# Routing in halves, roots on GpSimd, later y and overflow table, and unread products in TensorE's waits

### What does this kernel compute?

```python
def rmsnorm(x, g):
    return x * rsqrt(mean(x * x, -1) + 1e-6) * g
def swiglu(h, w1, w3, w2):
    return (silu(h @ w1) * (h @ w3)) @ w2
def moe_ffn(h, router, we1, we3, we2):           # 8 experts, 1024 -> 3584 -> 1024
    top_vals, top_idx = top_k(h @ router, 2)
    top_w = softmax(top_vals)
    combine = sum(one_hot(top_idx, 8) * top_w[..., None], -2)
    return sum(combine[..., e:e+1] * swiglu(h, we1[e], we3[e], we2[e]) for e in range(8))
for layer in range(2):
    x = x + token_mixer(rmsnorm(x, norm1[layer]), ...)   # convolutions and gates, six projections
    h = rmsnorm(x, norm2[layer])
    x = x + (swiglu(h, w1, w3, w2) if layer == 0 else moe_ffn(h, router, we1, we3, we2))
out = rmsnorm(x, final_norm)
```

### What was edited?

It touches four stretches. At the start, products of `ones` that nobody reads stand in TensorE's waits. In the routing, tile 1's residual, gain, squares and transposes go in halves, the roots of this norm move from VectorE to GpSimd, `transposed_lo` goes ahead of the first ranking, selection and counts are fp32r, slots are learnt from one fp32r product of four columns (the weight as a high and a low part), and unread products stand in the waits. Between experts, ScalarE splits one more unit before it weights y. At the end, the overflow table is made in the last fixed expert and the first expert waits only for `over`; the last expert's y, scatter, add, squares and stores go in halves, and the final norm's tile 1 is multiplied by GpSimd, VectorE and ScalarE. The roots on VectorE take the two tiles in turns. The diff, cut:

```diff
@@ gpsimd
+            eng.wait_ge(sumsq_ready, 2 * 3 + TT + 1)
+            a, y, w = (m[:, 2 * 3:2 * 3 + TT] for m in (sumsq, rstd, newton))
+            done(eng.tensor_tensor(a[:, 1:2], a[:, 1:2], sumsq[:, 12:13], ALU.add))
+            done(eng.tensor_scalar(a, a, RMS_EPS, 0.5, ALU.add, ALU.mult))
+            done(eng.tensor_scalar(y.bitcast(I32), a.bitcast(I32), -0.5, float(0x5F3759DF - (1 << 22)), ALU.mult, ALU.add))
+            for n in range(3):
+                done(eng.tensor_tensor(w, y, a, ALU.mult))
+                done(eng.tensor_tensor(w, w, y, ALU.mult))
+                done(eng.tensor_scalar(w, w, -1.0, 1.5, ALU.mult, ALU.add))
+                if n < 2:
+                    done(eng.tensor_tensor(y, y, w, ALU.mult))
+            eng.tensor_tensor(y, y, w, ALU.mult).then_inc(rstd_ready, 1)
...
+            eng.tensor_tensor(h[:, 1, 0:BANK], x[:, 1, 0:BANK], gain[:, 0:BANK], ALU.mult).then_inc(gained1_ready[0], 1)
@@ scalar, norm_block
+                else:
+                    for b in range(2):
+                        part = slice(BANK * b, BANK * (b + 1))
+                        eng.wait_ge(x_ready, 4 * (k - 1) + 3 + b)
+                        at = 2 * k + 1 if b else 12
+                        nc.scalar.activation(gates[:, 1, part], x[:, 1, part], ACT.Square, scale=float(D) ** -0.5,
+                                             accum_out=sumsq[:, at:at + 1]).then_inc(sumsq_ready, 1)
+                        transposed_hi(r, 1, (b,))
@@ scalar, y_high
-                eng.wait_ge(unit_done, moe_unit("down", i, MOE_CHUNKS, 1).n + 1)
                 for b in range(2):
+                    if b == 0:
+                        eng.wait_ge(y_part_done, scattered(i) + 1)
+                    else:
+                        eng.wait_ge(unit_done, moe_unit("down", i, MOE_CHUNKS, 1).n + 1)
@@ scalar, body
                         hi(moe_unit("w1", j, 0, u))
+                    hi(moe_unit("w3", j, 0, 0))
                     y_weighted(i)
-                    up(j, 0, 2)
+                    up(j, 0, 3)
@@ scalar, end
+            for b in range(2):
+                eng.wait_ge(gained1_ready[b], 1)
+                part = h[:, 1, BANK * b:BANK * (b + 1)]
+                nc.scalar.activation(part, part, ACT.Copy, scale=rstd[:, 9:10]).then_inc(out1_ready, 1)
+            eng.wait_ge(out1_ready, 2)
+            eng.dma_start(out_part(1, 1), h[:, 1, BANK:D]).then_inc(stored, 16)
@@ vector, routing
+                transposed_lo(5, 1)
                 chosen_of(0)
-                transposed_lo(5, 1)
-                roots(3)
                 chosen_of(1)
...
-                eng.wait_ge(count_done, 1)
+                eng.wait_ge(places_done, 1)
@@ vector, slots_of
+                done(v.tensor_copy(learnt[:, :, :, 1], weight))
+                done(v.tensor_tensor(learnt[:, :, :, 2], weight, learnt[:, :, :, 1], ALU.subtract))
+                done(v.tensor_copy(learnt[:, :, :, 3], learnt[:, :, :, 2]))
+            def overflowing():
+                eng.wait_ge(count_done, 1)
+                nc.vector.tensor_scalar(over[:, :], ps[:, COUNT_BANK, 0:E], float(P) + 0.5, None,
+                                        ALU.is_gt).then_inc(over_ready, 1)
@@ vector, start and body
                     slots(i)
-                    overflow()
+                    overflowing()
...
                     lo(moe_unit("down", i, MOE_CHUNKS, 1))
+                    if isinstance(i, int):
+                        overflow()
                     y_low(i)
@@ tensor, first_products
+                def in_between(n):
+                    for _ in range(n):
+                        mm(ps[:, 7, 0:P], ones[:, :], ones[:, :], start=True, stop=True)
+                in_between(3)
                 eng.wait_ge(first_gain_landed, 16)
...
+                in_between(2)
                 eng.wait_ge(pool_step, 2)
                 transposes(0, 0, h_ready, 1)
+                in_between(1)
@@ tensor, routing
+                def in_between(n, bank):
+                    for _ in range(n):
+                        mm(ps[:, bank, :], actT_hi[:, 0, 0:P], w_hi[Unit(MOE0).split][:, 0:BANK], start=True, stop=True)
+                eng.wait_ge(unit_hi, MOE0 + 1)
...
                     if t == 0:
-                        transposes(5, 1, h_ready, 3 * TT + 2)
+                        in_between(2, 1)
+                        eng.wait_ge(h_part_ready, 1)
+                        transposes(5, 1, h_ready, 3 * TT + 2, in_parts=True)
+                        in_between(1, 3)
...
-                count(0, before, 0, True, True)
-                count(1, ones, 0, True, False)
-                count(COUNT_BANK, ones, 0, True, False)
+                count(0, before_r, 0, True, True)
+                count(1, ones_r, 0, True, False)
+                count(COUNT_BANK, ones_r, 0, True, False)
+                in_between(2, 3)
                 eng.wait_ge(chosen_ready, 2)
-                count(1, before, 1, False, True)
-                count(COUNT_BANK, ones, 1, False, True).then_inc(count_done, 1)
+                count(1, before_r, 1, False, True).then_inc(places_done, 1)
+                count(COUNT_BANK, ones_r, 1, False, True).then_inc(count_done, 1)
+                in_between(2, 3)
```

More of the change, by code:

```diff
@@ L148, in trunk @@
         before = sb("before", [P])
-        sumsq = sb("sumsq", [10])
+        ones_r = sb("ones_r", [P], F32R)
+        before_r = sb("before_r", [P], F32R)
+        sumsq = sb("sumsq", [13])
         rstd = sb("rstd", [10])
@@ L167, in trunk @@
         total = sb("total", [TT])
-        route = sb("route", [E, 4 * TT])
+        route = sb("route", [E, 2 * TT])
+        learnt = sb("learnt", [E, TT, 4], F32R)
         token_of = sb("token_of", [TT])
@@ L179, in trunk @@
         items = sb("items", [1 + 2 * E], I32)
-        cur = sb("cur", [4 * TT])
+        cur = sb("cur", [2 * TT])
+        cur_learnt = sb("cur_learnt", [TT, 4], F32R)
         cur_weight = sb("cur_weight", [TT])
-        sel = sb("sel", [TT, P])
+        sel = sb("sel", [TT, P], F32R)
         selT = sb("selT", [SEQ], F32R)
         silu = gates
+        pair_gt, pair_eq = (m[:, 0:TT * E * E].rearrange("p (t e j) -> p t e j", t=TT, e=E) for m in (ln_sum, ln_sd))
         pair_sum = ln_rstd
@@ L263, in trunk @@
         chosen_ready = sem("chosen_ready")
+        places_done = sem("places_done")
         count_done = sem("count_done")
+        over_ready = sem("over_ready")
+        h_part_ready = sem("h_part_ready")
+        rounded_ready = sem("rounded_ready")
         items_ready = sem("items_ready")
@@ L283, in trunk @@
         stored = sem("stored")
+        y_part_done = sem("y_part_done")
+        gained1_ready = [sem(f"gained1_ready{b}") for b in range(2)]
+        out0_ready = sem("out0_ready")
+        out1_ready = sem("out1_ready")
         DVE_TILES = NC // 2
@@ L343, in for_items @@
             with eng.Fori(0, E - 1) as i:
-                body(i, lambda: (i + 1, i + 1, 0))
+                body(i, lambda: (i + 1,) * 2 + (0,))
             body(E - 1, None)
@@ L358, in load_gain, with out_part @@
                           ).then_inc(gain_landed, 16)
+        def out_part(t, b):
+            return out.rearrange("b (t p) d -> p (b t) d", p=P)[:, t, BANK * b:BANK * (b + 1)]
         @block.sync
@@ L406, in _ @@
                     item(i, eng.value_load(items[0:1, bass.ds(i + 1, 1)], min_val=0, max_val=E - 1))
[L407 to L411, removed]
+            for b in range(2):
+                eng.wait_ge(out0_ready, b + 1)
+                eng.dma_start(out_part(0, b), h[:, 0, BANK * b:BANK * (b + 1)]).then_inc(stored, 16)
+                if b == 0:
+                    eng.wait_ge(out1_ready, 1)
+                    eng.dma_start(out_part(1, 0), h[:, 1, 0:BANK]).then_inc(stored, 16)
+            eng.wait_ge(stored, 64)
         @block.gpsimd
@@ L511, in _ @@
                                        y_tok, None, compute_op=ALU.add).then_inc(sum_landed, 16)
+            n = items_of(eng)
+            eng.wait_ge(x_ready, n * 4 + (RELOADED - 4 * (E - 1) - 2))
+            eng.wait_ge(gain_landed, 16 * 4)
+            eng.tensor_tensor(h[:, 1, 0:BANK], x[:, 1, 0:BANK], gain[:, 0:BANK], ALU.mult).then_inc(gained1_ready[0], 1)
         @block.scalar
@@ L526, in norm, with transposed_hi @@
                     eng.wait_ge(x_landed[t], 16)
-                elif k < 4:
+                else:
                     eng.wait_ge(x_ready, 4 * (k - 1) + 2 * t + 2)
-                squares = h[:, t, :] if k == 4 else gates[:, t, 0:D]
-                nc.scalar.activation(squares, x[:, t, :], ACT.Square, scale=float(D) ** -0.5,
+                nc.scalar.activation(gates[:, t, 0:D], x[:, t, :], ACT.Square, scale=float(D) ** -0.5,
                                      accum_out=sumsq[:, 2 * k + t:2 * k + t + 1]).then_inc(sumsq_ready, 1)
-            def transposed_hi(r, t):
-                for b in range(2):
+            def transposed_hi(r, t, parts=range(2)):
```

(138 more changed lines are left out.)

17 lines of the change are left out of this document (9 added, 8 removed).

### What did one profiled run look like?

The page is one execution under the profiler, slowest core; times in us unless marked ns, Lnnn a source line. Parts: engine busy times, 40 slices in busy tenths (PEclk is TensorE's granted clock), DMA queues, the critical chain, the costliest instruction groups (busy, mean ns, idle before and its releaser), DMA issues.

```text
span 1495.8 us, 19373 instructions
## 1 busy us (share of the span) xinstructions
PE 1469.2 (98%) x6720; PEld 1210.4 (81%) x6720; DVE 1211.9 (81%) x968; ACT 1010.5 (68%) x831; POOL 179.9 (12%) x180
## 2 busy tenths in 40 slices
PE   8999999999999999999999999999999999999996
PEld 6887888888887778888888888888888888888885
DVE  5898645547898688888888888888888888888886
ACT  5775543444786477777777777777777777777774
POOL 2790000000790100000000000000000000000000
PEclk9999999999999899999999999999999999999999
DMA  9645555546555589999999999999999999999993
GB/s 350 203 169 169 203 191 184 195 153 227 180 187 169 183 319 378 389 360 391 372 354 394 379 359 392 387 361 376 390 371 365 393 382 357 387 385 351 386 368 135
DMA packets 192444, 457.95 MB, mean 306 GB/s; under 512 B 7473, under 2 KB 9569, under 8 KB 192402
## 3 DMA queue, kind: packets, MB, share of 16 engines
q1 hardware_dynamic: 188594, 444.63, 81.9%
q0 software_dynamic: 3808, 12.77, 3.0%
HBM read 449.50 MB, written 7.86 MB: 306 GB/s over the span
## 4 chain that ended last, share of the span: by engine, by line
PE 91%; DVE 4%; ACT 3%; issue 1%; DVEq 0%; DMA 0%; ACTq 0%
PE ps L1328 29%; PE ps L1330 29%; PE ps L1329 29%; PE ps L1540 2%; ACT w_hi L521 2%; DVE w_lo L822 2%; PE ps L1408 1%; PE ps L1633 0%; ACT b_tok L760 0%; PE ps L1417 0%; DVE actT_lo L886 0%; PE ps L1371 0%; DVE h L850 0%; PE ps L1623 0%; ACT actT_hi L537 0%
## 5 line engine op out<-in xcount | busy, mean ns | idle before, releaser
L822 DVE TENSOR_TENSOR w_lo<-raw,w_hi 128x2048 fp32r<-128x2048 f32 x418 | 959.3, 2306 | 226.7 <-ACT w_hi L521 224.4
L521 ACT ACTIVATE w_hi<-raw 128x2048 fp32r<-128x2048 f32 x420 | 804.2, 1917 | 255.0 <-PE ps L1330 255.0
L1328 PE MATMUL ps<-w_hi,actT_hi 128*128 128x512 f32 (+1 forms) x1440 | 566.9, 394 | 6.2 <-DVE actT_lo L886 2.6
L1330 PE MATMUL ps<-w_hi,actT_lo 128*128 128x512 f32 (+1 forms) x1440 | 558.4, 388 | 0.0
L1329 PE MATMUL ps<-w_lo,actT_hi 128*128 128x512 f32 (+1 forms) x1440 | 557.9, 387 | 0.0
L1328 PEld LDWEIGHTS ps<-w_hi,actT_hi 128*128 128x128 f32 x1440 | 270.9, 188 | 64.1 <-DVE w_lo L822 4.9
L1330 PEld LDWEIGHTS ps<-w_hi,actT_lo 128*128 128x128 f32 x1440 | 270.8, 188 | 56.3
L1329 PEld LDWEIGHTS ps<-w_lo,actT_hi 128*128 128x128 f32 x1440 | 271.2, 188 | 52.4
L1328 PE MATMUL ps<-w_hi,branch_hi 128*128 128x512 f32 x600 | 236.2, 394 | 0.6 <-DVE branch_lo L1038 0.6
L1330 PE MATMUL ps<-w_hi,branch_lo 128*128 128x512 f32 x600 | 234.1, 390 | 0.0
L1329 PE MATMUL ps<-w_lo,branch_hi 128*128 128x512 f32 x600 | 233.8, 390 | 0.0
(11 more groups left out here) (178 smaller groups left out, 495.3 us busy)
## 6 DMA issues: line engine op xcount, KB each, us to landing
raw<-in_l_moe_w SPq DMA_DIRECT2D x336, 1024.0 KB, 7.2
raw<-in_l_w_in SPq DMA_DIRECT2D x35, 1024.0 KB, 5.2
raw<-in_l_ffn_w SPq DMA_DIRECT2D x33, 1024.0 KB, 5.1
raw<-in_l_w_o SPq DMA_DIRECT2D x8, 1024.0 KB, 4.9
raw<-in_l_w_b SPq DMA_DIRECT2D x4, 1024.0 KB, 4.8
raw<-in_l_w_a SPq DMA_DIRECT2D x4, 1024.0 KB, 4.9
gain<-in_l_norm POOLq DMA_DIRECT2D x3, 512.0 KB, 4.4
sum_rows<-x POOLq DMA_DIRECT2D x3, 512.0 KB, 6.1
```

What stands on the lines that cost most here:

```text
L521: nc.scalar.activation(w_hi[u.split][:, :], raw[u.raw][:, :], ACT.Copy).then_inc(unit_hi, 1)
L822: nc.vector.tensor_tensor(w_lo[u.split][:, :], raw[u.raw][:, :], w_hi[u.split][:, :], ALU.subtract).then_inc(unit_lo, 1)
L1328: mm(dst, act_hi, wh, start=start, stop=False)
L1330: return mm(dst, act_lo, wh, start=False, stop=stop)
```

### What were the times without the change?

| what | value |
|---|---|
| median of three runs | 1497.08 us |
| the profiled execution: time, span | 1497.49 us, 1495.8 us |
| TensorE busy, VectorE busy, ScalarE busy | 1469.2 us, 1211.9 us, 1010.5 us |
| router products begin; first expert product begins | 504.20 us; 522.70 us |
| last expert product begins (0.39 us long) | 1480.89 us |
| last VectorE work begins | 1489.95 us |

### Did it help?

Run time went down by 0.7%.

The kernel after takes 1486.59 us (median of 4 runs, 1485.89 to 1487.6) against 1497.42 us of the kernel before beside it (median of 4). The ratio is 0.993, with a 95% interval from 0.9918 to 0.9941: 10.8 us by the medians. The profiled executions have spans of 1495.8 and 1485.8 us, 10.0 us apart.

The account below looks back on a forecast made before the run. TensorE was taken to bound mixers, dense layer and experts, so gains came where it is not the bound: routing 5.0, experts 1.5, end 3.0, start 1.0, sum 10.5 us, giving 1486.6 us, range 1482.5 to 1491.0.

Parts of the forecast that it names:

- ScalarE's order between experts: Between experts: ScalarE splits the third unit before weighting y, seven times; 1.5 us counted of 2.5 us of waits for w_lo.
- The overflow table: TensorE's wait for the overflow table goes away; 1.2 us, counted within the routing's 5.0 us.
- The routing without the table: Between last mixer product and first expert product: overlapping gains from gather, router products, transposes, counts and roots, counted as 3.8 us.
- a gather at full clock: In the routing: the gather, 5.45 us at half clock, loses about 2.5 us if the clock holds.
- the 2.3 us of roots that VectorE was to lose: In the routing: VectorE loses 2.3 us of roots ahead of the second ranking, overlapping the routing's other gains.
- The danger that was named: Strongest way to slower: GpSimd's fifteen root steps over 0.6 us each delay the gather, clock still falls; 1501 us, slower 0.02.
- The end: After the last expert product: y starts about 1.3 us earlier, squares in halves, last multiplications on two engines; 3.0 us.
- The start: Early products: busier waits bring the pace of 0.23 us instead of 0.43 us before about 14.9 us; 1.0 us.

### Why the total came out as forecast, and which terms did not

The forecast total (10.5 us faster) met the measured one (10.8 by the medians, 10.0 between the profiled spans) by luck: the term for the order between experts was far too small, the shorter products that learn an expert's slots were put at nothing between experts, and against these stood three terms that were too large in the profiled execution. The mechanisms hold only in part.

**Main cause: ScalarE's order between experts, forecast 1.5 us, measured 4.0 to 4.1.** With that one edit alone in the kernel before, the time went from 1496.75 to 1493.01 us and the stretch between the first and the last expert product shrank by 4.11 us; with it taken back in the kernel after, the stretch grew by 4.00 us. The change is that ScalarE splits the third weight unit of the next expert before it weights y of the last one. The mechanism was as told: before, ScalarE's 1.27 us of weighting y stood ahead of a split that TensorE needs soon after, and the products waited for w_lo once in each of seven crossings. The mis-sized step was to take the idle time that the waits view lists (2.5 us in all, 2.0 of it seven times 0.28) as the upper bound of what could be won. The records of back-to-back products overlap: 0.39 us long, 0.227 us from start to start. A gap first uses up the overlap of 0.16 us, and only the rest is listed as a wait; after it the next product starts late once more. By the starts a crossing lost 0.55 us. The overlap is what the Trainium skill describes on the page "TensorE: Matmul & The Clock Gate", in the section "Step-by-step: what each phase is for": the drain of one product hides behind the fill of the next, and an isolated one can't hide it. The trace agrees, with 0.227 us between starts and 0.39 us of record.

**The overflow table, forecast 1.2 us, 1.45 by the starts.** TensorE's wait for the table, now made in the last expert, was also priced by the listed idle time. The kernel after with ScalarE's order put back has 2.06 us less between the first and the last expert product than the kernel before. Beside the table, the products that learn an expert's slots account for about 0.9 us of it (0.46 us instead of 0.59 from product to product, seven times), which the forecast put at nothing between experts; a new stall takes 0.3 us back. No run separates these.

**The routing without the table, forecast 3.8 us, measured 2.02.** Two and a half microseconds were to come from a gather at full clock. In the change most of it stayed at half: the granted clock fell to 0.50 (1.2 of 2.4 GHz) shortly after 512 us, while TensorE waited for the rankings, and rose at about 519 us, near the gather's end. The gather took longer than before, 5.74 us from its start to the next product against 5.29 (517.05 to 522.34), because it began earlier relative to the rise. The term was also too large for a clock that holds: before, the gather was read as all at half clock, but the clock rose at 520.5 us and its last 1.8 us ran at full. With 19 unread products in the routing instead of seven the clock rose ahead of the gather, which then took 3.49 us, 1.80 us less than before, but it also started 1.29 us later than in the kernel after, counted from the first router product. The seven unread products held the clock only from about 509.5 us to 512.2 us: without any of them it fell at 509.5 us, and the stretch took 16.54 us instead of 16.48.

What the routing did gain came from tile 1's ranking, which ended 10.6 us after the first router product before and 8.5 us after. Two things stood ahead of it in the kernel before. VectorE's roots ended at 512.56 us, and then it waited 0.58 us more for tile 1's router products:

```profile
513.14 0.17 DVE L1119 TENSOR_REDUCE logits<-ps 128x8 f32<-128x16 f32 x1 [0.58 <-PE ps L1600]
```

These ran at half clock, from 509.52 to 513.11 us; after, they ran at full clock, from 508.27 to 510.43 us. So the 2.3 us of roots that VectorE was to lose were hidden behind TensorE there, and moving them pays only because the router products now end sooner. In the kernel after, with the roots put back on VectorE, the gather started 1.82 us later and the stretch took 1.09 us more. So in the kernel after their place is worth 1.1 of the 2.0 us, part of the shorter chain being lost again to the gather's clock. The other 0.9 us are with the halves, the earlier low parts and the fp32r counts, which no run separated. The danger that was named, that GpSimd's fifteen steps of the root take over 0.6 us each and hold back the gather, came true only in small: they took 4.07 us (508.18 to 512.25), 0.27 us a step, and with ScalarE's scaling behind them h was ready at 514.47 us, 0.5 us after `sel` (513.97). It is h, and no longer VectorE's `sel`, that the gather now waits for.

**The end, forecast 3.0 us, measured 1.73.** The mechanism was right up to the store. By the timelines, counted from the start of the last expert product: the last add into x ends 1.09 us earlier (5.48 to 4.39), the squares 1.51 us, the last multiplication 2.63 us (11.54 to 8.91). Then 0.9 us goes back, a term that the sum left out: from the last multiplication's end to the span's end it is 3.37 us before and 4.27 us after, with four stores of 256 KB in place of two of 512 KB. By the trace the last store is issued 0.25 us after its data instead of 0.03, lands 3.20 us later instead of 2.73 though it is half as large, and the span ends 0.8 us after that instead of 0.6. What in the four stores costs this wasn't tried.

**The start, forecast 1.0 us, measured 0.19 in the profiled executions.** Unread products in TensorE's waits were to bring the faster pace of the early products earlier. Starts 0.23 us apart set in at 14.6 us after and at 15.4 us in the kernel before (the forecast read 14.9). Of the four profiled executions with these products, two had the faster pace from 10.6 us on and the first router product at 502.87 and 503.18 us, the other two at 504.01 and 504.17, against 504.20 to 504.26 in the three without. So the gain was 1.0 to 1.4 us in two executions and at most 0.25 us in the others; what decides between them stays open.

### What carries over to other kernels?

Price a stall of a full TensorE by the starts of its products, not by the idle time listed: here a listed 0.28 us cost 0.55 us, and seven of them were the largest term of the change. When an engine serves a bottleneck and something else at the same point, put the bottleneck's work first; one split moved ahead gave 4.1 us. Before work is taken off an engine, look at what its next step waits for: the roots on VectorE ended 0.58 us before the products that the ranking needed. Keeping TensorE's clock up pays only if it is up where TensorE itself sets the time: seven products that nobody read held the clock from 509.5 to 512.2 us and left the gather behind them at half.

### What was not expected of the hardware?

The clock fell in a stretch that TensorE's records fill: with 19 unread products in the routing instead of seven it was busy 1.00 us of each microsecond from 511 to 513 us, and the granted clock still went from 1.00 to a mean of 0.57 between 512 and 513 us. Those records end by a model, as the Trainium skill says on the page "Perfetto Trace Analysis", in the section "Tensor Engine Instruction (MATMUL, LD_WEIGHTS)", so full rows needn't mean a steady engine. What made the clock fall there stays open.

ScalarE's order also changed how long GpSimd's indirect add of y takes to issue: 1.58 to 1.59 us at the median where y is weighted first (the kernel before, and the kernel after with the order put back), 2.35 to 2.36 us where the split goes first (the kernel after, and the kernel before with that order alone). It is off the path, and its cause wasn't tried.
